# Half of an input loaded by an indirect gather issued ahead of a weight stream, with token blocks dealt anew to eight cores

## The chip, the cores and the metric

The kernel runs on all 8 cores of one Trainium2 chip. Every core executes the same program on its own inputs, without talking to the others. The time is device microseconds of the slowest core. A core has five engines with queues of their own: TensorE (PE, with its weight loads as PEld), VectorE (DVE), ScalarE (ACT), GpSimd (POOL) and SyncE (SP), which here only issues transfers. DMAs are issued from the queues of SP, ACT and POOL and are carried by 16 DMA engines per core. Semaphores order the work between engines.

## The reference

One layer of a streaming encoder on 256 tokens of width 2048, all float32:

```
h = layer_norm(x)
z = h @ w_in                                 # ssm input, q and kv latents, rope key, two gates
attn = chunk_causal_attention(q, k, v)       # multi-head latent attention, 16 heads, chunks of 64 tokens
ssm  = y * sigmoid(y @ w_glu), y = gelu(s5_ssm(u_ssm))           # recurrence forward in time
merged = sigmoid(g_attn) * (attn @ w_proj_attn) + sigmoid(g_ssm) * (ssm @ w_proj_ssm)
h = layer_norm(ALPHA * h + merged @ w_out)
expert = top-16 of 128 x 128 product keys, for each token and each of 8 heads
y = sum over experts of gate * gelu(h . u_tab[expert]) * v_tab[expert]
out = layer_norm(ALPHA * h + y)
```

Attention sees the tokens of the same chunk of 64 and of all chunks before; the recurrence sees all tokens before. So a token needs the first layer norm, the key and value latents and the SSM input of its past as well.

## The kernel before

**Tiling.** The 256 tokens are cut into 8 blocks of 32, one for each core. A core computes the results of its own 32 tokens, and recomputes what it needs of the past. For that the host lays out 256 places for each core (`context`): the tokens before its block, latest first, then for an even block the next 32 tokens, which belong to the same chunk of 64, and at the end its own 32. Places for which there is no token are rows of zeros. The places are put into two tiles of 128 partitions and 2048 columns: tile 0 of `x` holds places 96 to 223, tile 1 holds places 0 to 95 and the 32 own ones. Block b has rows for 32(b+1) places of tile 1 if b is below 3, and for all 128 from block 3 on. In the kernel before, core c works on block c, and both tiles are loaded whole, 1 MB each.

**The stream.** All weights come as a stream of units of 1 MB (128 partitions x 2048 columns; one, `kr`, is half of that) into a ring of 8 slots (`ring`), later of 14 (`extra`). The order of the units is written out by hand in `PLAN`, and every engine walks the same list `STEPS`. SP issues the units one after the other (L485); from the ninth unit on each one waits until TensorE has used the unit that held its slot before (`s_used`). Units named `ssm` and `kv` are multiplied with all 256 tokens (L1308, L1318: 16 matmuls of 512 columns), the others with the 32 own tokens (L1296: 8 matmuls).

**The start.** SP issues the two tiles of x (L468), the constants `early` (L469), unit 0 (L470), the SSM matrices `bc_in` (L471) and then seven more units. ACT issues the SSM parameters `prm` (L504). DVE clears two buffers (L884, L885), works out the SSM angles from `prm` (L827 to L837), and then takes the layer norm's statistics of tile 0 and tile 1, in this order (L892). From these follow the deviation (ACT, L496), the normalised x (L903 on DVE, L517 on ACT), 32 transposes on TensorE (L1267) and `hT` (L526), which every unit of the first stages needs. The first unit's products start behind it. After the normalisation DVE goes on with the powers of the SSM (`ssm_powers`, ending in the semaphore `s_pw`) and its matrices. GpSimd writes small constants at the start (L692 to L723, the unit matrix `ident` among them), waits for `s_pw`, and then doubles tables of powers without a break (L701 to L706), which TensorE transposes later (L1383).

**The experts.** At the end of the stream the top-k search finds 128 experts for each token. Their rows are gathered by GpSimd with indirect DMAs of 128 rows of 8 KB: 32 of `experts_u` (L788) and 32 of `experts_v` (L794). An expert drawn by more than one token of the core is fetched once from `experts_v`: the index of a repeated one is set out of bounds, and that row is left out of the transfer. DVE forms the dot products (L1170), and TensorE adds up the weighted rows of v (L1615) before the last norm. Each gather of v waits for a flag (L1213) that ACT, DVE and TensorE work out from comparisons of all picks.

The lines of the start on SP are:

```python
            for t in range(TT):
                sp.dma_start(x[:, t, :], a["x"][t]).then_inc(s_x[t], 16)
            sp.dma_start(early[:], a["early"]).then_inc(s_const, 16)
            sp.dma_start(ring[0][:], stream_unit(0)).then_inc(s_land[0], 16)
            sp.dma_start(bc_in[:], a["ssm_bc"]).then_inc(s_bc, 16)
```

Of the kernel before, what the change touches and what calls it, by code (L numbers as in the profile page):

```python
# [27 lines left out]
U32 = mybir.dt.uint32  # L28
# [4 lines left out]
P = 128  # L33
CORES = 8
T = 256
TO = T // CORES
TT = T // P
OWN = T - TO
D = 2048
# [193 lines left out]
def build(nc, a, out):  # L233
    with ExitStack() as ctx:
# [3 lines left out]
        def at(name, kib, shape, dt=F32, more=0):  # L238
            return nc.alloc_sbuf_tensor_at(name, shape, dt, offset=BASE + int(kib * 1024) + more)
# [117 lines left out]
        sum_w = at("sum_w", 168, [P, TILES, TO])  # L357
        sum_rows = [at("sum_rows0", 192, [P, 512]), at("sum_rows1", 214.5, [P, 512])]
        later = at("later", 217, [P, P])
        count = at("count", 217, [P, TILES, 3], F32, 512)  # L360
# [7 lines left out]
        s_acc = {"A": sem("sums_emptied_by_scalar"), "D": sem("sums_emptied_by_vector")}  # L368
        s_empty = {"A": sem("small_emptied_by_scalar"), "D": sem("small_emptied_by_vector")}
        s_x = [sem(f"x_landed{t}") for t in range(TT)]  # L370
        s_par, s_bc, s_const, s_late, s_q_g = (sem("ssm_params_landed"), sem("ssm_matrices_landed"),
# [93 lines left out]
        @block.sync  # L465
        def _(sp):
            for t in range(TT):
                sp.dma_start(x[:, t, :], a["x"][t]).then_inc(s_x[t], 16)  # L468
            sp.dma_start(early[:], a["early"]).then_inc(s_const, 16)  # L469
            sp.dma_start(ring[0][:], stream_unit(0)).then_inc(s_land[0], 16)  # L470
            sp.dma_start(bc_in[:], a["ssm_bc"]).then_inc(s_bc, 16)  # L471
            n = 0
            for u, (stage, b, p) in enumerate(UNITS):
                if UNIT_BEFORE[u] is not None:
                    sp.wait_ge(s_used, UNIT_BEFORE[u] + 1)
                elif HOME[u] == SLOTS - 1:
                    sp.wait_ge(s_bu, EIGHTS)
                elif HOME[u] >= RING:
                    sp.wait_ge(s_carry, SC)
                if u == 0:  # L480
                    n += 1
                elif stage == "kr":
                    sp.dma_start(unit_slot(u)[:, 0:KC * ROPE], a["kr"]).then_inc(s_land[HOME[u]], 16)
                else:
                    sp.dma_start(unit_slot(u)[:], stream_unit(n)).then_inc(s_land[HOME[u]], 16)  # L485
                    n += 1
            sp.wait_ge(s_rows, 2)
            sp.dma_start(out, res[:]).then_inc(s_outd, 16)
            sp.wait_ge(s_outd, 16)

        @block.scalar
        def _(act):
# [9 lines left out]


            act.dma_start(prm[:, 0:3, :], a["ssm_prm"]).then_inc(s_par, 16)  # L504
            act.wait_ge(s_par, 16)
# [184 lines left out]
        def _(pool):  # L690
            step = Chain(pool, s_pool)
            pool.iota(iota16[:], [[1, TOPK]], 0, 0, allow_small_or_imprecise_dtypes=True).then_inc(s_iota, 1)  # L692

# [104 lines left out]
        def _(dve):  # L798
# [58 lines left out]
            def ssm_matrices():  # L857
# [24 lines left out]
                dve.sem_inc(s_bb, 1)  # L882

            step(dve.memset(bb_rows[:], 0.0))  # L884
            step(dve.memset(c_blk[:], 0.0))  # L885
# [781 lines left out]


def context(core):

    first = TO * core
    places = np.full(T, -1)
    places[:first] = np.arange(first)[::-1]
    past = places >= 0
    places[OWN:] = np.arange(first, first + TO)
    if core % 2 == 0:
        places[OWN - TO:OWN] = np.arange(first + TO, first + 2 * TO)

    near = OWN - P
    order = np.concatenate([np.arange(near, OWN), np.arange(near), np.arange(OWN, T)])  # L1680
    return places[order], past[order]
# [62 lines left out]
```

## Time and profile before

| | |
|---|---|
| median of 3 runs | 600.9 us (599.2 to 600.93) |
| the profiled execution | 600.52 us |
| span of its slowest core (core 2) | 598.6 us |
| spans of all cores | 591.4 to 598.6 us |
| busy: TensorE, DVE, POOL, ACT | 74%, 44%, 34%, 30% of the span |
| bytes moved by DMA on core 2 | 196.79 MB, mean 329 GB/s |
| of it: queue of SP / gathers of POOL | 131.89 MB / 63.08 MB |

The span of a core goes from its first to its last instruction; the time of an execution is 1.92 us longer than the longest span. A profile divides the span into 40 slices and gives the share of each in which an engine, or the mean of the 16 DMA engines, was busy. Landing is the time from a DMA's issue to its completion as its semaphore shows it. An engine's idle time is put down to what released it.

### The profile page before, as it was taken

To read this page: it belongs to the slowest core of one execution; us is meant where nothing else is said; L and a number is where in the kernel's file an instruction comes from. 1 tells how busy PE (TensorE), PEld (TensorE's weight loads), DVE (VectorE), ACT (ScalarE), POOL (GpSimd) and SP (SyncE) were. 2 spreads that over 40 slices of the span, in tenths; PEclk is the share of its full clock that TensorE was granted. 3 is DMA by queue.
4 is the path that set the end of the run, shared out by engine and by line. 5 is a ranking of instruction groups with operands and counts; after the bars stand their busy time and mean duration, and the time that the engine had idled before them with its cause. 6 is when DMAs were issued, how large, how long until landed. Compare 5 with 4: busy or idle time off the path is not lost. (4 is left out here: it accounts for less than half of the span.)

```text
span 598.6 us, 7014 instructions; the slowest of 8 cores (591.4 to 598.6 us)
## 1 busy us (share of the span) xinstructions
PE 445.1 (74%) x2616; PEld 195.0 (33%) x2616; DVE 264.7 (44%) x776; ACT 180.8 (30%) x262; POOL 203.7 (34%) x250
## 2 busy tenths in 40 slices
PE   0799878999899979785766558676404665899994
PEld 0444333347454335362110012354301112234342
DVE  6840100038796110100000020677899999799302
ACT  3601213100311243211010002111198989396000
POOL 2199898800055100000000000033366668534310
PEclk9999989999799989799865657777557555899898
DMA  8999999999999999999999999999999999979993
GB/s 239 324 353 347 345 328 328 348 346 345 343 327 333 342 344 348 347 317 342 345 348 351 343 319 343 344 342 338 344 303 347 337 343 339 329 268 312 339 346 122
DMA packets 28180, 196.79 MB, mean 329 GB/s; under 512 B 3893, under 2 KB 4021, under 8 KB 4318
## 3 DMA queue, kind: packets, MB, share of 16 engines
q1 hardware_dynamic: 18432, 131.89, 64.8%
q0 software_dynamic: 9216, 63.08, 31.0%
q10 hardware_dynamic: 498, 1.37, 0.8%
q8 instruction: 21, 0.34, 0.3%
q14 instruction: 13, 0.11, 0.1%
HBM read 200.10 MB, written 0.26 MB: 335 GB/s over the span
## 5 line engine op out<-in xcount | busy, mean ns | idle before, releaser
L788 POOL DMA_INDIRECT extra<-in_experts_u,idx x16 | 27.0, 1687 | 193.7 <-DVEq L1159 176.5
L1577 PE MATMUL bank<-same,own_w 128*32 128x512 f32 (+2 forms) x288 | 60.7, 736 | 43.2 <-DVE own_w L1176 19.4
L1308 PE MATMUL bank<-ring,hT 128*128 128x512 f32 x128 | 58.0, 608 | 2.2 <-DMA ring<-in_stream 2.2
L675 ACT ACTIVATE same<-picks,pick_m 128x2048 f32<-128x2048 f32 (+13 forms) x34 | 49.9, 1496 | 18.0 <-PE bank L1577 17.8
L1296 PE MATMUL bank<-ring,hT 128*32 128x512 f32 x376 | 51.3, 650 | 5.3 <-DMA ring<-in_stream 4.7
L681 ACT ACTIVATE same<-same 128x2048 f32<-128x2048 f32 (+13 forms) x34 | 47.7, 1402 | 0.3
L915 DVE TENSOR_TENSOR ssm_m<-bank,bb_rows 128x512 f32<-128x512 f32 x16 | 10.3, 684 | 65.2 <-PE bank L1398 65.1
L1577 PEld LDWEIGHTS bank<-same,own_w 128*32 128x32 f32 x288 | 12.7, 124 | 80.0 <-issue 46.2
L1170 DVE SCALAR_TENSOR_TENSOR extra<-extra,h_rep 128x2048 f32<-128x2048 f32 x16 | 36.1, 2285 | 0.0
L1170 DVE SCALAR_TENSOR_TENSOR ring<-ring,h_rep 128x2048 f32<-128x2048 f32 x16 | 35.9, 2286 | 0.0
L794 POOL DMA_INDIRECT ring<-in_experts_v,rest_of x18 | 28.5, 1585 | 20.5 <-issue 8.6
L1308 PEld LDWEIGHTS bank<-ring,hT 128*128 128x128 f32 x128 | 24.4, 195 | 33.8 <-issue 32.3
L788 POOL DMA_INDIRECT ring<-in_experts_u,idx x16 | 23.7, 1481 | 29.5 <-issue 25.3
L496 ACT ACTIVATE dev<-dev 128x2 f32<-128x2 f32 (+2 forms) x5 | 1.0, 203 | 89.8 <-DVE dev L985 87.6
L761 POOL TENSOR_TENSOR xs<-z_own,turns 128x512 f32<-128x512 f32 x4 | 5.1, 1272 | 57.3 <-DVE z_own L972 57.3
L1296 PE MATMUL bank<-ring,mixT 128*32 128x512 f32 x72 | 16.5, 1009 | 10.1 <-DMA ring<-in_stream 9.4
L794 POOL DMA_INDIRECT extra<-in_experts_v,rest_of x14 | 14.5, 1039 | 27.7 <-DVE rest_of L1213 15.0
L588 ACT ACTIVATE powers<-bank 128x512 f32<-128x512 f32 x16 | 9.2, 597 | 42.0 <-PE bank L1383 42.0
L1069 DVE SCALAR_TENSOR_TENSOR res<-res,bank 128x512 f32<-128x512 f32 x1 | 0.7, 687 | 47.9 <-PE bank L1296 47.9
L544 ACT ACTIVATE part<-bank 128x512 f32<-128x512 f32 x13 | 7.7, 592 | 46.5 <-PE bank L1296 37.5
L1615 PE MATMUL bank<-extra,sum_w 128*32 128x512 f32 x112 | 20.8, 626 | 1.1 <-DMA extra<-in_experts_v,rest_of 1.1
L1615 PE MATMUL bank<-ring,sum_w 128*32 128x512 f32 x144 | 20.4, 647 | 1.0 <-DMA ring<-in_experts_v,rest_of 1.0
(338 smaller groups left out, 793.2 us busy)
## 6 DMA issues: line engine op xcount, KB each, us to landing
ring<-in_stream SPq DMA_DIRECT2D x93, 1024.0 KB, 22.7
extra<-in_stream SPq DMA_DIRECT2D x29, 1024.0 KB, 29.7
x<-in_x SPq DMA_DIRECT2D x2, 1024.0 KB, 8.8
bc_in<-in_ssm_bc SPq DMA_DIRECT2D x1, 1024.0 KB, 15.6
keysT<-in_keysT ACTq DMA_DIRECT2D x1, 1024.0 KB, 11.6
ring<-in_kr SPq DMA_DIRECT2D x1, 512.0 KB, 22.0
ring<-in_experts_v,rest_of POOLq DMA_INDIRECT x18, 12.3
extra<-in_experts_u,idx POOLq DMA_INDIRECT x16, 14.9
```

What stands on the lines that cost most here:

```text
L544: act.activation(part[n % 2][:], acc_of(stage, b)[:], ACT.Copy).then_inc(s_acc["A"], 1)
L588: act.activation(powers[:, 2 * k:2 * k + 2].rearrange("p s r k -> p (s r k)"), turn_bank(k)[:], ACT.Copy).then_inc(s_turned, 1)
L675: act.activation(same[q % SAME][:, c0:c1], picks[:, h0 + c0:h0 + c1], ACT.Square, bias=pick_m[:, n // PER, n % PER:n % PER + 1], scale=2.0 ...
L681: act.activation(same[q % SAME][:, c0:c1], same[q % SAME][:, c0:c1], ACT.Relu, bias=1.0, scale=-1.0, accum_out=count[:, n, 1 + y[1]:2 + y[ ...
L788: pool.indirect_dma_start(out=slot(g)[:], out_offset=None, in_=a["experts_u"], in_offset=at_).then_inc(s_gath[g % SLOTS], 16)
L794: pool.indirect_dma_start(out=slot(g)[:], out_offset=None, in_=a["experts_v"], in_offset=at_, bounds_check=NEXPERT - 1, oob_is_err=False). ...
L915: last = dve.tensor_tensor(m[c], v, b, ALU.mult)
L1170: dve.scalar_tensor_tensor(slot(g)[:], slot(g)[:], 1.0, h_rep[:], ALU.mult, ALU.mult, accum_out=dot[:, b, i // 4, i % 4:i % 4 + 1]).then_i ...
L1296: last = pe.matmul(o, source[stage](k), w[:, 512 * j:512 * (j + 1)], start=p == 0, stop=p == parts - 1)
L1308: last = pe.matmul(o[t][:], hT[:, 4 * p + j, t * P:(t + 1) * P], w[:, 512 * j:512 * (j + 1)], start=p == 0 and j == 0, stop=p == 3 and j == 3)
L1577: last = pe.matmul(bub[h][32 * j:32 * (j + 1), c:512], own_w[:, n, :], same[PIECE[n, h] % SAME][:, 512 * j + c:512 * (j + 1)], start=n == ...
L1615: last = pe.matmul(acc[0][TO * c:TO * (c + 1), :], sum_w[:, n, :], slot(g)[:, 512 * c:512 * (c + 1)], start=False, stop=n == TILES - 1)
```

## The change

Tile 1 of x is no longer laid out by the host and loaded whole. Each core gets all 256 rows of x in their natural order (`x_far`) and a column of 128 row numbers (`places`), as floats, in which a place without a token has the number 1024. ACT issues the load of this column ahead of `prm`. DVE clears tile 1 of x, as its first instruction. GpSimd, ahead of everything else it does, waits for the column, turns it into integers, waits for the cleared tile, and issues an indirect DMA that gathers the rows by their numbers; numbers over 255 are out of bounds, and their rows stay zero. Then it raises `s_asked`.

SP issues tile 0 (`x_near`), the constants and the SSM matrices, and then waits for `s_asked` before it issues unit 0 and the rest of the stream. The SSM matrices thereby go ahead of unit 0.

The blocks are dealt to the cores in another order: cores 0 to 7 work on blocks 0, 3, 4, 7, 1, 2, 5, 6. The host puts the results back in order. Tile 0 is still loaded whole, with its zeros.

```diff
+        place_f = at("place_f", 217, [P, 1])
+        place = at("place", 217, [P, 1], U32, 64)
...
+        s_place, s_clear, s_asked = sem("places_landed"), sem("far_x_cleared"), sem("far_x_asked_for")
...
         @block.sync
         def _(sp):
-            for t in range(TT):
-                sp.dma_start(x[:, t, :], a["x"][t]).then_inc(s_x[t], 16)
+            sp.dma_start(x[:, 0, :], a["x_near"]).then_inc(s_x[0], 16)
             sp.dma_start(early[:], a["early"]).then_inc(s_const, 16)
+            sp.dma_start(bc_in[:], a["ssm_bc"]).then_inc(s_bc, 16)
+            sp.wait_ge(s_asked, 1)
             sp.dma_start(ring[0][:], stream_unit(0)).then_inc(s_land[0], 16)
-            sp.dma_start(bc_in[:], a["ssm_bc"]).then_inc(s_bc, 16)
...
+            act.dma_start(place_f[:], a["places"]).then_inc(s_place, 16)
             act.dma_start(prm[:, 0:3, :], a["ssm_prm"]).then_inc(s_par, 16)
...
             step = Chain(pool, s_pool)
+
+            pool.wait_ge(s_place, 16)
+            step(pool.tensor_copy(place[:], place_f[:]))
+            pool.wait_ge(s_clear, 1)
+            at_ = bass.IndirectOffsetOnAxis(ap=place[:, 0:1], axis=0)
+            pool.indirect_dma_start(out=x[:, 1, :], out_offset=None, in_=a["x_far"], in_offset=at_, bounds_check=T - 1,
+                                    oob_is_err=False).then_inc(s_x[1], 16)
+            pool.sem_inc(s_asked, 1)
             pool.iota(iota16[:], [[1, TOPK]], 0, 0, allow_small_or_imprecise_dtypes=True).then_inc(s_iota, 1)
...
+            dve.memset(x[:, 1, :], 0.0).then_inc(s_clear, 1)
             step(dve.memset(bb_rows[:], 0.0))
...
+BLOCK = (0, 3, 4, 7, 1, 2, 5, 6)
...
-    for core in range(CORES):
+    for core in BLOCK:
         places, past = context(core)
         some = places >= 0
-        xc = np.zeros((T, D), np.float32)
+        xc = np.zeros((P, D), np.float32)
...
-        xc[some], rope[some] = rows[places[some]], turns[places[some]]
+        xc[some[:P]], rope[some] = rows[places[:P][some[:P]]], turns[places[some]]
...
-            "x": xc.reshape(TT, P, D),
+            "x_near": xc,
+            "x_far": np.ascontiguousarray(rows),
+            "places": np.ascontiguousarray(np.where(some, places, 4 * T)[P:].astype(np.float32).reshape(P, 1)),
...
-    parts = np.stack([r.results[c]["out"] for c in range(CORES)]).reshape(CORES, 4, TO, 512)
+    parts = np.stack([r.results[BLOCK.index(b)]["out"] for b in range(CORES)]).reshape(CORES, 4, TO, 512)
```

## Rows read from the trace of the kernel before

**Rows 1.** All cores: span from first to last instruction, granted TensorE clock.
```profile
core 0: 596.8 us, clock 0.825
...
core 2: 598.6 us, clock 0.826
...
core 6: 595.7 us, clock 0.823
core 7: 591.4 us, clock 0.817
```

**Rows 2.** Core 2, 40 slices of the span: busy tenths of the DMA engines.
```profile
DMA  8999999999999999999999999999999999979993
```

**Rows 3.** Core 2, stretches: PE, PEld, DVE, ACT, POOL busy; granted clock, DMA share, GB/s.
```profile
2.00:9.00 7.00, 0.00 (x0) 0.00 (x0) 2.86 (x3) 0.71 (x2) 2.33 (x8) 1.00 0.94 262
9.00:16.00 7.00, 0.00 (x0) 0.00 (x0) 6.69 (x19) 3.14 (x5) 0.00 (x0) 1.00 0.97 301
30.00:60.00 30.00, 30.00 (x115) 12.48 (x117) 7.54 (x13) 1.68 (x3) 28.43 (x31) 1.00 1.01 350
120.00:240.00 120.00, 111.25 (x749) 56.97 (x742) 59.26 (x167) 27.20 (x50) 20.57 (x22) 0.96 1.00 341
```

**Rows 4.** The same view from 520 to 540 us, of cores 2, 6, 7.
```profile
520.00:540.00 20.00, 18.69 (x147) 6.92 (x139) 15.61 (x47) 15.63 (x17) 6.89 (x7) 1.00 0.84 283
...
520.00:540.00 20.00, 18.60 (x146) 6.93 (x143) 17.23 (x55) 17.31 (x19) 6.35 (x7) 1.00 0.87 289
...
520.00:540.00 20.00, 18.61 (x146) 7.54 (x144) 18.40 (x64) 18.15 (x23) 9.19 (x10) 1.00 0.94 344
```

**Rows 5.** Core 2, DMA issues: count, KB each, median us from issue to landing.
```profile
out<-res SPq DMA_DIRECT2D x1, 256.0 KB, 2.0
...
prm<-in_ssm_prm ACTq DMA_DIRECT2D x1, 48.0 KB, 7.8
```

**Rows 6.** Core 2, timeline (start us, us, instruction): the first gather.
```profile
387.60 1.18 POOL L788 DMA_INDIRECT extra<-in_experts_u,idx  x1 [176.51 <-DVEq L1159]
```

**Rows 7.** Core 2, timeline of the first 27 us: issues, memset, statistics, transposes, tables.
```profile
0.75 0.86 SPq L468 DMA_DIRECT2D x<-in_x  x2
...
1.25 1.76 DVE L884 MEMSET bb_rows<- 128x2048 f32 x1 [1.25 <-PEq L1735]
...
2.13 1.23 SPq L470 DMA_DIRECT2D ring<-in_stream  x1
...
4.53 0.15 POOL L723 MEMSET powers<- 128x32 f32 x1
...
8.92 0.19 DVE L802 TENSOR_TENSOR prm<-prm 128x32 f32<-128x32 f32 x1 [3.65 <-ACT prm L506]
...
10.59 4.84 DVE L892 BATCH_NORM_STATS2 stats<-x 128x6 f32<-128x512 f32 x8
...
18.89 4.75 PE L1267 MATMUL bank<-eyes,x 128*128 128x128 f32 x28 [18.89 <-ACT x L517]
...
24.47 1.07 PE L1296 MATMUL bank<-ring,hT 128*32 128x512 f32 x8
...
26.49 0.23 POOL L701 TENSOR_TENSOR tab_m<-powers,lam_pw 128x16 f32<-128x16 f32 x1 [21.81 <-DVEq L855]
```

**Rows 8.** Core 2, line L468, the two tiles of x: issues, and their landing.
```profile
L468 SPq DMA_DIRECT2D x<-in_x x2: 382/401/420, 0.8 to 1.2; - x2
...
DMA to landing us min/median/max: 7.6/8.8/10.1
```

**Rows 9.** Core 2, line L788, the gathers of u: landing.
```profile
DMA to landing us min/median/max: 12.1/14.9/17.8
```

**Rows 10.** Core 2, timeline of TensorE from 30 to 125 us.
```profile
33.53 14.00 PE L1308 MATMUL bank<-ring,hT 128*128 128x512 f32 x32
...
93.93 0.66 PE L1383 MATMUL bank<-eyes,powers 128*128 128x128 f32 x4 [1.46 <-POOLq L728]
```

**Rows 11.** Core 2, line L485, the units issued at 47.6 and at 114.7 us: landing.
```profile
DMA to landing us min/median/max: 8.9/8.9/8.9
...
DMA to landing us min/median/max: 10.5/10.5/10.5
```

## The prediction

> **What bounds the kernel now.** I read the view of all cores first. The slowest, core 2, takes 598.6 us, cores 0 and 6 take 596.8 and 595.7, and core 7, the first, 591.4 [rows 1]. The profiled execution took 600.52 us, so 1.92 us lie around its span; the median of the three runs is 600.9, and my sum is made against 600.52. Then the line of DMA shares: nine tenths or more in 37 of 40 slices, with exceptions at the start, once near 530 us, and at the end [rows 2]. From 120 to 240 us core 2 moves 341 GB/s with its DMA engines busy all the time [rows 3]. So the kernel is bound by its 196.8 MB, and 1 MB of stream (1.049 million bytes) costs 1.05/0.341 = 3.1 us. A change therefore pays or costs through three things only: bytes not moved, time in which the engines have nothing to move, and the tail after the last byte. The dip near 530 us is the exception: core 2 moves 283 GB/s there, core 7 344 [rows 4]; that is 61 GB/s x 20 us = 1.2 MB, or 3.6 us, because gathers of v wait for flags. Core 6 is as slow there (289), so this is part of why cores 2 and 6 end late.
>
> **The bytes.** Rows of the second tile of x that exist number 32(b+1) for blocks b = 0, 1, 2 and 128 for blocks 3 to 7 (from `context`: up to 96 past rows and 32 own ones). The gather skips 96, 64 and 32 rows of 8 KB on three cores, 0.79, 0.52 and 0.26 MB, or 2.3, 1.5 and 0.8 us at 341 GB/s. Five cores save nothing. In the new dealing they are cores 1, 2, 3, 6 and 7 (blocks 3, 4, 7, 5, 6), and of those core 2 is the slowest of before.
>
> How far one core's saving reaches the others no row shows. The Trainium skill (HBM Reference, Specifications (TRN2)) says that two cores share one memory domain of about 716 GB/s; twice the 341 GB/s is 682, which fits, and by it the savings stay in the pairs 0/1 and 4/5. The sum is the same by either reading, as core 2 is in neither.
>
> **The start of the stream.** Before, SP tells x, the constants, unit 0, the SSM matrices and seven more units within about 8 us, and the engines always have work. After, unit 0 waits for `s_asked`: nothing of the stream is issued until GpSimd has issued the gather, and behind that wait on SP stand all the units. The chain, on core 2:
> - `places` is issued on ACT ahead of `prm`, 128 pieces on the same queue. `prm` itself landed 7.8 us after its issue at 0.76 [rows 5], at 8.6. `places` lands between 2.8 (the 2.0 us that a lone transfer, the result's 256 KB, took at the end [rows 5]) and 8.6. I take 8.0, near prm's, as it runs beside the same first megabyte of x.
> - GpSimd copies one column (its small operations take 0.2 us) and issues the gather: 1.18 us for the first of the kernel [rows 6]. With two semaphores that is 8.0 + 0.4 + 1.2 = 9.6.
> - SP then issues unit 0; from SP's first issue at 0.75 [rows 7] to the first bytes takes about 1.3 us (none before 2.0; the rate below is counted from there), so unit 0 flows from 11.0.
> - Meanwhile x's first tile and the SSM matrices, with small pieces 2.15 MB, flow from 2.0 us at 262 GB/s [rows 3] until 10.2.
>
> The engines are idle 0.8 us at most, nothing if the gather's bytes come at once, and 1.4 us if `places` lands at 8.6; with 2.8 nothing. I take 0.4 us, and it is no term of its own, as will be seen. GpSimd's preamble (iota, the unit matrix, four memsets), queued behind the two waits, was done at 4.7 us and shifts to about 13; its first reader is TensorE at 18.9, and GpSimd itself is next needed at 26.5 [rows 7]. The memset of x's second tile adds 1.76 us (that of `bb_rows` has the same shape) on DVE, which sat idle 3.65 us waiting for `prm` [rows 7]; without that cover it would cost its 1.76 us. `prm`, one place later on its queue, is covered by the next step.
>
> **The second tile lands later.** It was issued at 1.2 us and landed 10.1 us later, at 11.3 [rows 8]. DVE read it from 13.0 (the fifth of eight statistics that start at 10.59 and take 4.84 us [rows 7]). Now it flows beside unit 0, piece by piece: 2 x 1.05 MB at 301 GB/s [rows 3] are 7.0 us, less 0.4 us for its lead, so 10.2 + 6.6 = 16.8. Bounds: alone on the engines it needs 3.5 us and lands at about 14.0. If it queues behind issued stream as the expert gathers do, it lands 12.1 to 14.9 us after its issue at 8.4 [rows 9], at 20.5 to 23.3. I take 16.8, since no stream is queued at its issue. Its statistics, and all that follows from them (deviation, transposes, hT, the first unit's products at 24.47, DVE's tables, GpSimd's powers at 26.49 [rows 7]), move by 16.8 - 13.0 = 3.8 us (bounds 1.0 and 7.5 to 10.3).
>
> The Trainium skill (DMA: Bandwidth & Descriptors, Queues, rings and completion order) says that an engine changes queues only after a whole packet of some 9 to 17 descriptors. By that the gather's eight rows per engine would pass in one turn ahead of unit 0, and the sum would be the second rival's. The row of `prm` speaks against it: eight pieces per engine took 7.8 us beside x.
>
> **What covers the delay.** Eight units lie in the ring, so the stream runs on while TensorE waits. From 24.5 to 47.5 us TensorE is always busy [rows 3, 7]: three units of the SSM projection, 7 us each (two of them, 32 matmuls, take 14.00 us [rows 10]), hold their slots. The unit that the third frees is told at 47.6 us and lands 8.9 us later [rows 11]; this is the thinnest place. On a dry queue a unit would land in about 6.6 us: x's first tile took 7.6, of which 1.05/0.262 = 4.0 are transfer, which at the 350 GB/s of a full stream are 3.0. So 8.9 - 6.6 = 2.3 us of backlog are left there. Bounds: 1.3 if a dry unit takes 7.6, and 4.6 by the lone 256 KB in 2.0 us with 2.3 us more for the other 768 KB. A shift of 3.8 leaves the engines dry for 3.8 - 2.3 = 1.5 us. An idle at the start moves the stream as well and so widens this margin by as much; that is why only the larger of the two counts. The next thin place is at 114.7 us, landing 10.5 us after issue [rows 11], 3.9 us of backlog. GpSimd's powers, which TensorE awaits at 93.9 us [rows 10], shift there by the full 3.8 us, less than 3.9 + 1.5: nothing is added.
>
> After that the stream is the bound and the loss stays. **Sum**: 600.52 + 1.5 = 602.0 us, or 0.25% more. A measurement of this kernel can tell about 0.3%, 1.8 us, from no change. The bounds give 600.5 (1.0 - 4.6, below zero) to 606.7 (7.5 - 1.3) at the near end of the queued case, 609.5 at the far one.
>
> **Rivals.**
> - *The gather queues behind the stream* (slower). SP hears only that the gather was issued, not that its bytes move; if hardware-made descriptors of units 0 to 7 reach the engines first, the gather waits as the expert gathers do [rows 9]. Shift 7.5, loss 7.5 - 2.3 = 5.2 us: 605.7. It decides from a landing of 17.1 us on, where the loss passes 1.8 us. For it: no expert gather landed under 12.1 us. Against it: those were issued into a full ring of units, this one ahead of all of them. It shades into the forecast.
> - *The delay is covered* (no change). The gather passes in one turn or ahead of unit 0, lands near 14, shift 1.0, under 2.3: the stream never runs dry, and the slowest core saves nothing: 600.5. If savings reach all cores, 1.57 MB/8/0.341 = 0.6 us less: 599.9.
> - *The dealing moves the tail* (faster). If the dip near 530 us belongs to block 2, it goes to core 5, which gives back 0.8 us and, with 96 rows, waits less. The slowest is then a core of today's 595.7 with the loss of 1.5: 597.2 + 1.9 = 599.1; covered, 597.6. For it: cores 2 and 6 are slow there and core 7 is not [rows 4]. Against it: the work in that stretch is the same on every block but for the rows drawn, and no row ties the dip to a block.
> - *The change doesn't do what it says* on blocks 3 to 7, which have no row to skip. This is certain, and in the sum.
>
> **Chances.** Forecast 0.50 (its own range 600.7 to 603.4), queued gather 0.18, covered 0.20, moved tail 0.12. Slower by over 0.3% is beyond 602.3 on this execution (602.7 against the median): all of the queued case and 0.22 of the forecast, 0.40. Faster by over 0.3%: most of the moved tail, and runs that differ, 0.12. Within: 0.48. Range 599.0 to 606.0: below it lies part of the moved tail, above it the far half of the queued case.
>
> **What would show it.** In the profile after: `places` landing near 8 us; SP's issue of unit 0 near 9.7 instead of 2.1; the second tile landing near 16.8, TensorE's first transpose near 22.7 instead of 18.9; the third SSM unit freed near 51, and after it one slice with a few per cent less moved; 0.79, 0.52 and 0.26 MB less on cores 0, 4 and 5. I am wrong if transposes begin before 21, if DMA shares show no gap near 50 us, or if the slowest core is one of 0, 4, 5.

## The result, and the profile after

The changed kernel takes 611.2 us (median of 10 runs) beside 600.9 for the kernel before: a ratio of 1.016, 95% interval 1.013 to 1.0189, or 9.6 us slower. The ratio leaves out one of the ten runs, of 621.69 us, in which the cores of one die ran at a lower clock. The forecast was 602.0 with a range up to 606. The profiled execution of after took 609.01 us, 8.5 more than the 600.52 of before.

The view of all cores of after:

```profile
core 0: 603.6 us, clock 0.821
...
core 2: 602.2 us, clock 0.833
core 3: 607.1 us, clock 0.837
core 4: 603.7 us, clock 0.826
core 5: 602.7 us, clock 0.818
```

The slowest is core 3 (block 7). Cores 0, 4 and 5, which gather 32, 64 and 96 rows, move 0.79, 0.52 and 0.26 MB less than a full tile, as forecast, and none of them is in front of core 2, which gathers all. The granted clock is as before [rows 1]. The page, core 3, its DMA shares and rates in 40 slices of 15 us:

```profile
DMA  6995999999999999999999999999999999989994
GB/s 204 324 326 204 289 335 349 344 348 341 322 330 347 340 347 343 320 344 343 343 349 338 321 349 344 346 343 332 322 344 339 341 343 337 321 286 309 335 346 165
```

Before, every slice from the second on was nine tenths or more until 530 us [rows 2]. Now the first has six and the fourth five; behind 75 us the picture is the old one. So the loss arises in the first 75 us. The timeline of core 3 (start, us, instruction, the idle before it and what ended it):

```profile
0.75 0.41 ACTq L507 DMA_DIRECT2D place_f<-in_places  x1
...
9.12 0.19 POOL L698 CAST place<-place_f 128x1 uint32<-128x1 f32 x1 [8.67 <-DMA place_f<-in_places]
...
10.07 0.33 SPq L474 DMA_DIRECT2D ring<-in_stream  x1
10.26 1.15 POOL L701 DMA_INDIRECT x<-in_x_far,place  x1 [0.95 <-POOL place L698]
10.44 4.55 SPq L488 DMA_DIRECT2D ring<-in_stream  x7
...
24.15 2.47 DVE L905 BATCH_NORM_STATS2 stats<-x 128x6 f32<-128x512 f32 x4 [10.15 <-DMA x<-in_x_far,place]
...
30.08 4.83 PE L1280 MATMUL bank<-eyes,x 128*128 128x128 f32 x28 [30.08 <-ACT x L521]
```

Two things are to be seen. SP issues unit 0 at 10.07, 0.19 us *before* the gather's own row begins, though the raise of `s_asked` stands behind the gather in GpSimd's code. And DVE waits 10.15 us for tile 1, whose statistics begin at 24.15, where they began at 13.0 on core 2 of before [rows 7]; TensorE's first transpose comes at 30.08. The landing of the gather (L701) on the same core, counted from the start of its row:

```profile
DMA to landing us min/median/max: 13.9/13.9/13.9
```

The stretches of core 3 (PE, PEld, DVE, ACT, POOL busy; clock, DMA share, GB/s):

```profile
9.00:16.00 7.00, 0.00 (x0) 0.00 (x0) 3.94 (x12) 3.37 (x6) 4.67 (x13) 1.00 0.75 248
16.00:24.00 8.00, 0.00 (x0) 0.00 (x0) 0.00 (x0) 0.00 (x0) 0.00 (x0) 1.00 0.99 313
...
44.00:48.00 4.00, 4.00 (x16) 1.61 (x9) 3.83 (x7) 0.00 (x0) 3.69 (x7) 1.00 0.69 195
48.00:52.00 4.00, 4.00 (x10) 1.72 (x10) 0.58 (x2) 0.00 (x0) 3.69 (x7) 1.00 0.86 350
52.00:56.00 4.00, 4.00 (x11) 1.73 (x10) 0.00 (x0) 0.00 (x0) 3.77 (x6) 1.00 0.75 272
56.00:60.00 4.00, 4.00 (x23) 1.75 (x25) 0.00 (x0) 0.60 (x1) 3.84 (x4) 1.00 0.00 0
60.00:64.00 4.00, 4.00 (x37) 1.74 (x30) 0.00 (x0) 0.65 (x2) 3.92 (x3) 1.00 0.67 195
```

From 44 to 64 us the DMA engines miss 0.31 + 0.14 + 0.25 + 1.00 + 0.33 of 4 us each, 8.1 us, while TensorE is busy throughout. For most of this time it works on the second and third SSM unit:

```profile
44.71 14.00 PE L1321 MATMUL bank<-ring,hT 128*128 128x512 f32 x32
```

They hold their slots of the ring, SP has no free slot to fill (between 36 and 70 us it waits 19.9 us for products of SSM units), and the engines run out of work. This is the thin place that the prediction named, where the least work is queued ahead of the engines. From 9 to 16 another quarter of 7 us, 1.8 us, is missing.

Why the gather lands so late shows in its bytes. The view of the queues of core 3 from 10.2 to 16 us and from 16 to 24 us (queue, kind, packets, MB, share; q0 carries the gathers, q1 what SP issued):

```profile
q1 hardware_dynamic: 185, 1.35, 74.9%
...
q1 hardware_dynamic: 199, 1.46, 59.6%
q0 software_dynamic: 144, 1.05, 39.4%
```

For 5.8 us after the gather began only SP's transfers flow. Then the gather's 1.05 MB go beside 1.46 MB of stream and need nearly the whole 8 us.

### The profile page after: what moved, and what is told of

It is laid out like the page before. It is cut to its first block and busy times, and to the rows that moved or that the text cites. A ratio compares the mean times of both kernels' runs of the same rounds, so it can differ in the third digit from the quotient of the medians.

```text
span 607.1 us, 7020 instructions; the slowest of 8 cores (602.2 to 607.1 us)
## 1 busy us (share of the span) xinstructions
PE 443.1 (73%) x2616; PEld 191.7 (32%) x2616; DVE 266.7 (44%) x777; ACT 180.7 (30%) x262; POOL 198.0 (33%) x252
## 5 line engine op out<-in xcount | busy, mean ns | idle before, releaser
L800 POOL DMA_INDIRECT extra<-in_experts_u,idx x16 | 22.0, 1376 | 195.9 <-DVEq L1172 175.4
L1321 PE MATMUL bank<-ring,hT 128*128 128x512 f32 x128 | 59.5, 621 | 1.4 <-DMA ring<-in_stream 1.4
L928 DVE TENSOR_TENSOR ssm_m<-bank,bb_rows 128x512 f32<-128x512 f32 x16 | 10.3, 684 | 64.9 <-PE bank L1411 64.7
L1321 PEld LDWEIGHTS bank<-ring,hT 128*128 128x128 f32 x128 | 24.8, 199 | 34.8 <-issue 33.9
L800 POOL DMA_INDIRECT ring<-in_experts_u,idx x16 | 25.3, 1582 | 31.1 <-issue 29.0
L806 POOL DMA_INDIRECT ring<-in_experts_v,rest_of x18 | 23.6, 1310 | 23.3 <-issue 12.5
L1280 PE MATMUL bank<-eyes,x 128*128 128x128 f32 x32 | 5.5, 345 | 30.2 <-ACT x L521 30.1
L1309 PE MATMUL bank<-ring,mixT 128*32 128x512 f32 x72 | 17.4, 1061 | 10.3 <-DMA ring<-in_stream 9.5
L806 POOL DMA_INDIRECT extra<-in_experts_v,rest_of x14 | 16.0, 1144 | 27.1 <-issue 12.6
L1628 PE MATMUL bank<-extra,sum_w 128*32 128x512 f32 x112 | 19.8, 599 | 2.3 <-DMA extra<-in_experts_v,rest_of 2.3
## 6 DMA issues: line engine op xcount, KB each, us to landing
bc_in<-in_ssm_bc SPq DMA_DIRECT2D x1, 1024.0 KB, 10.4
ring<-in_experts_v,rest_of POOLq DMA_INDIRECT x18, 13.6
```

Of the source, the lines that this page charges most:

```text
L800: pool.indirect_dma_start(out=slot(g)[:], out_offset=None, in_=a["experts_u"], in_offset=at_).then_inc(s_gath[g % SLOTS], 16)
L806: pool.indirect_dma_start(out=slot(g)[:], out_offset=None, in_=a["experts_v"], in_offset=at_, bounds_check=NEXPERT - 1, oob_is_err=False). ...
L928: last = dve.tensor_tensor(m[c], v, b, ALU.mult)
L1309: last = pe.matmul(o, source[stage](k), w[:, 512 * j:512 * (j + 1)], start=p == 0, stop=p == parts - 1)
L1321: last = pe.matmul(o[t][:], hT[:, 4 * p + j, t * P:(t + 1) * P], w[:, 512 * j:512 * (j + 1)], start=p == 0 and j == 0, stop=p == 3 and j == 3)
L1628: last = pe.matmul(acc[0][TO * c:TO * (c + 1), :], sum_w[:, n, :], slot(g)[:, 512 * c:512 * (c + 1)], start=False, stop=n == TILES - 1)
```

## The experiments

The theory behind the first of them: the change is slow because tile 1 lands late, everything behind it shifts, and past 2.3 us of shift the stream runs dry at the thin place. Rivals: the new dealing, the hold on the stream by itself, the gather as an instruction, and something other than the late tile.

**The dealing alone.** The kernel before with `BLOCK` in its two loops on the host.

> The kernel before, with only the dealing of the blocks changed (cores 0 to 7 work on blocks 0, 3, 4, 7, 1, 2, 5, 6). Theory of the late tile: the loss of the change comes from tile 1 of x landing late, so the dealing alone costs nothing, 599 to 603 us beside 600.9. Rival, the dealing: neighbouring cores or a die get a worse mix of blocks, and at least 5 of the 10 us are found here, 606 us or more, with no later first transpose.

Measured: 0.9969 (0.9934 to 1.0003). First transposes lie at 17.6 to 20.4 us, median 18.8. The dealing costs nothing; whether it gains up to 0.7% the interval leaves open.

**The hold alone.** After, without the gather and the memset; the host lays out tile 1 and SP loads it whole behind tile 0. The column, its conversion and SP's wait stay.

```diff
             sp.dma_start(x[:, 0, :], a["x_near"]).then_inc(s_x[0], 16)
+            sp.dma_start(x[:, 1, :], a["x_far"]).then_inc(s_x[1], 16)
...
-            pool.indirect_dma_start(out=x[:, 1, :], out_offset=None, in_=a["x_far"], in_offset=at_, bounds_check=T - 1,
-                                    oob_is_err=False).then_inc(s_x[1], 16)
```

> The change without its gather: tile 1 is loaded whole by SP right behind tile 0, the row numbers are loaded and turned into integers as in the change, and SP still waits for GpSimd's word before it issues unit 0; the dealing is the new one, DVE's memset of tile 1 is left out. Theory of the late tile: x, the constants and the SSM matrices, 3.2 MB, keep the DMA engines busy until 12 to 13 us, unit 0 is issued at 8 to 10, so the hold is covered and the time is 599 to 603 us; first transpose at 18 to 20 us. Rival, the hold: the stream starts 8 us later and all of it is lost, 606 to 610 us.

Measured: 1.0029 (0.9998 to 1.0059). But the first transposes came at 20.7 to 24.6, not as early as expected. Core 3's timeline says why:

```profile
10.16 0.19 POOL L699 CAST place<-place_f 128x1 uint32<-128x1 f32 x1 [9.71 <-DMA place_f<-in_places]
...
14.26 0.23 ACT L511 ACTIVATE prm<-prm 128x32 f32<-128x32 f32 x1 [11.29 <-DMA prm<-in_ssm_prm]
```

`prm`, one place later on ACT's queue and beside two tiles of x, is first read at 14.26, and DVE works on it before any statistics. So the run holds a small cost of its own, and the hold alone is at most some tenths of a per cent.

**Tile 1 late, without gather, hold or dealing.** The kernel before, with the dense load of tile 1 moved behind units 0 and 1 (`late_1`) or 0 to 3 (`late_3`, with a 3 in the place of the 1):

```diff
-            for t in range(TT):
-                sp.dma_start(x[:, t, :], a["x"][t]).then_inc(s_x[t], 16)
+            sp.dma_start(x[:, 0, :], a["x"][0]).then_inc(s_x[0], 16)
...
+                if u == 1:
+                    sp.dma_start(x[:, 1, :], a["x"][1]).then_inc(s_x[1], 16)
```

> The kernel before, with no gather, no hold and the old dealing; only the whole load of tile 1 is issued behind units 0 and 1 and the SSM matrices instead of second. Its bytes then end after 5.3 MB, at about 20 us instead of 11. Theory of the late tile: the statistics of tile 1 start at about 20 instead of 13, everything behind shifts by 7 us, 2.3 us are covered, and the stream runs dry once for 4 to 6 us around 45 to 60 us: 605 to 607 us. Both rivals (hold, dealing): neither is in this kernel, 600.9 us.

> As the last, but tile 1 is issued behind units 0 to 3, so its bytes end after 7.4 MB, at 26 to 27 us. Theory of the late tile: shift 13 to 14 us, loss 10 to 12 us, 611 to 613 us, as much as the change cost, though nothing of the change is in it; each microsecond of shift beyond 2.3 costs one. Both rivals: 600.9 us.

Measured: 1.010 (1.0043 to 1.0157) and 1.0225 (1.0171 to 1.0279), with first transposes at 27.0 to 28.4 and 33.0 to 34.8. The rates of the page in 40 slices, `late_1`, then `late_3`:

```profile
GB/s 234 340 318 221 302 337 340 338 337 340 328 335 329 337 337 343 329 337 330 341 340 336 335 335 338 342 337 324 336 325 331 332 339 337 326 339 306 334 343 96
```

```profile
GB/s 249 337 250 205 271 330 342 336 341 340 328 328 337 333 339 335 326 345 332 335 343 339 328 341 330 346 338 300 331 332 331 337 333 339 332 331 325 339 336 79
```

The hole of after, in the fourth slice, is there with the start of the stream untouched, and it grows with the delay. The late tile alone makes it.

**No hold.** After without SP's wait and without `s_asked`.

```diff
-            sp.wait_ge(s_asked, 1)
...
-            pool.sem_inc(s_asked, 1)
```

> The change with SP's wait for GpSimd taken out: the stream is issued behind the SSM matrices at about 2 us, and the gather joins it 6 to 8 us later. Theory of the late tile: the gather's rows pass between those of a stream that is already queued, so tile 1 lands at least as late as in the change (20 to 25 us) while the stream itself starts earlier; the hold is worth its own 0 to 0.6% and no more: ratio to before 1.010 to 1.020. Rival, the hold: without it the loss is gone, 0.997 to 1.003. Second rival, the order: the hold does keep the way free for the gather, and without it tile 1 lands 5 us later still, 1.022 to 1.03.

Measured: 1.0136 (1.0108 to 1.0164). The gathers land 11.0 to 13.0 us after their start, where after has 11.5 to 14.4. With the whole ring issued ahead of it the gather is no later: the hold, as it was written, buys the gather nothing.

**The gather alone on the engines.** Is the long landing the gather's own latency or the stream beside it? SP waits until tile 1 has landed:

```diff
-            sp.wait_ge(s_asked, 1)
+            sp.wait_ge(s_x[1], 16)
```

> The kernel after, with SP waiting until tile 1 has landed instead of until its gather has been issued: behind tile 0 and the constants the gather is alone on the DMA engines, and no stream unit is in front of it. Theory A, the gather's own latency is about 5 us from issue to first bytes, whatever is queued: it lands 8 to 10 us after its issue (after: 11.5 to 14.4, prediction 7.6, which counted its transfer beside unit 0 and no latency of its own); first transposes at 23 to 26. The stream then starts at 18 to 20 us, so the engines idle some 6 to 8 us at the start, and that is the loss: ratio 1.009 to 1.015. Theory B, the 5 us are the queue of stream units ahead of it: it lands 5 to 6.5 us after its issue, first transposes at 20 to 22, idle 3 us: ratio 1.002 to 1.007.

Measured: 1.0035 (1.0016 to 1.0054), a landing of 4.1 to 7.0 us after the start, first transposes at 19.7 to 22.3. The ratio, the landing and the transposes are nearer theory B; only the idle at the start, some 5.8 us on core 3 between 9 and 20, is nearer A. (The prediction's landing was 8.4 us after the issue, from 8.4 to 16.8, not the 7.6 of the expectation.) Core 3, timeline, then the queues from 9.3 to 12.6 and from 12.6 to 16.1 us:

```profile
9.33 1.15 POOL L701 DMA_INDIRECT x<-in_x_far,place  x1 [0.95 <-POOL place L698]
...
16.35 0.33 SPq L474 DMA_DIRECT2D ring<-in_stream  x1
...
16.36 2.47 DVE L905 BATCH_NORM_STATS2 stats<-x 128x6 f32<-128x512 f32 x4 [2.61 <-DMA x<-in_x_far,place]
22.29 5.66 PE L1280 MATMUL bank<-eyes,x 128*128 128x128 f32 x32 [22.29 <-ACT x L521]
```

```profile
q1 hardware_dynamic: 61, 0.37, 27.1%
...
q0 software_dynamic: 144, 1.05, 82.4%
```

Alone, the gather's bytes begin 3.4 us after its start on core 3 and need 3.3 us; in after it was 5.8 and 7.8. Over the cores they begin 1.7 to 3.4 us after the start alone, and 4.5 to 5.9 us in after. So of 13.9 us half go with the stream beside it. Why the first bytes are later when other transfers are under way stays open. The kernel that starts the stream 6 us *later* (16.35 on core 3 instead of 10.07) is 1.2% *faster*: no slice behind the second is thin any more.

**The column first.** After with `places` issued by SP, ahead of tile 0, instead of by ACT.

> The change with one load moved: the row numbers go out on SP's queue ahead of tile 0 of x, not on ACT's queue beside it. Theory of the late tile: they land near 3 us instead of 6.4 to 8.3 after their issue at 0.75, everything in the chain to the gather moves up by 4 to 5 us, tile 1 lands at 16 to 19 us and the stream is let go at about 4 us: shift of the first transpose 4 to 7 us instead of 8 to 12, ratio to before 1.003 to 1.009. If the loss were in the gather itself (its way through the engines, not its start): ratio stays at 1.013 or above.

Measured: 1.0051 (1.0035 to 1.0068). Core 3:

```profile
2.84 0.19 POOL L698 CAST place<-place_f 128x1 uint32<-128x1 f32 x1 [2.39 <-DMA place_f<-in_places]
...
3.84 0.33 SPq L475 DMA_DIRECT2D ring<-in_stream  x1
4.03 1.15 POOL L701 DMA_INDIRECT x<-in_x_far,place  x1 [1.00 <-POOL place L698]
...
16.77 2.47 DVE L905 BATCH_NORM_STATS2 stats<-x 128x6 f32<-128x512 f32 x4 [4.39 <-DMA x<-in_x_far,place]
```

The same 512 bytes are converted at 2.84 instead of 9.12, and two thirds of the loss go. The column also changes its queue here, from ACT's to SP's; which of the two moves matters was not separated. The landing stays as slow (12.1 to 14.1), and SP is again let go 0.19 us ahead of the gather.

**Both, and the SSM matrices.** `places_alone` is the column first and the wait for the landing; `bc_behind` moves the SSM matrices back behind unit 0 besides.

> The kernel after with both of its late steps mended: the column of places goes first on SP's queue (as in places_first, where it landed 2.0 to 2.4 us after its issue), and SP holds the stream until tile 1 has landed (as in gather_alone, where the gather landed 4.3 to 7.0 us after its issue). Theory, the loss of after is the sum of a late column and of a gather queued behind stream, and an idle of the engines at the start costs its own length and no more: the gather is issued near 4, beside tile 0, and lands at 10 to 12; first transposes at 17 to 19.5, as before; unit 0 is issued at 10 to 12 and the engines idle 1 to 2 us: ratio 0.998 to 1.004. Rival, something else in the change costs (the hold, the dealing, the memset, the gather itself): ratio 1.005 or more though the first transposes are as early as before.

> places_alone with the SSM matrices issued behind unit 0, as in the kernel before, so that only tile 0 and the small constants are ahead of the gather. In places_alone the gather landed 8.7 to 12.0 us after its issue, beside 2.1 MB issued before it, and the engines of its slowest core were idle from 16 to 19 us and a third idle from 12 to 16: some 4.3 us, which is its loss of 0.68%. Theory, the loss is the idle at the start, and the gather is late by the bytes that were issued ahead of it: with 1 MB less ahead it lands 5 to 8 us after its issue, at 9.5 to 13, first transposes at 16 to 19.5, idle 2 to 3 us: ratio 1.001 to 1.005. Rival, the remainder is the gather, the memset or the dealing itself: ratio 1.006 or more as in places_alone, with the stream 3 us earlier.

Measured: 1.0068 (1.0043 to 1.0093) and 1.0041 (1.0022 to 1.0059). Mending both did not add up, and the first expectation missed: with the gather issued at 4 us, tile 0 and the SSM matrices, 2.1 MB, are still ahead of it, and it lands at 13 to 17, hardly sooner than in `gather_alone`. Its bytes begin 4.9 to 5.7 us after the gather's start, and 2.1 to 3.3 in `bc_behind`, where 1 MB less is ahead: it is not only the stream that holds them up. The second expectation held but for the idle, 3.6 us instead of 2 to 3. Stretches of the slowest core, `places_alone`, then `bc_behind`:

```profile
12.00:16.00 4.00, 0.00 (x0) 0.00 (x0) 0.39 (x1) 1.23 (x1) 0.00 (x0) 1.00 0.67 229
16.00:19.00 3.00, 0.00 (x0) 0.00 (x0) 2.14 (x4) 0.00 (x0) 0.00 (x0) 1.00 0.01 3
```

```profile
8.00:12.00 4.00, 0.00 (x0) 0.00 (x0) 3.57 (x10) 2.56 (x5) 2.08 (x7) 1.00 0.78 263
12.00:16.00 4.00, 0.00 (x0) 0.00 (x0) 3.36 (x10) 0.79 (x2) 0.00 (x0) 1.00 0.31 109
```

What remains is idle time of the engines while SP waits: 4.3 us in the one (loss 0.68%, 4.1 us), 3.6 in the other (0.41%, 2.5 us), whose transposes at 17.5 to 18.7 are those of before. Neither has a hole later. The gap does not always cost its own length: core 3 of `gather_alone` has 5.8 us of it and the kernel loses 2.1. Where the rest is regained was not tried.

**All rows gathered.**

```diff
-            "places": np.ascontiguousarray(np.where(some, places, 4 * T)[P:].astype(np.float32).reshape(P, 1)),
+            "places": np.ascontiguousarray(np.where(some, places, 0)[P:].astype(np.float32).reshape(P, 1)),
```

> The kernel after, in which a place without a token gathers row 0 instead of none, so that all eight cores gather 128 rows (the empty places then hold row 0 and not zeros, and the results of the first three blocks differ). Theory, the rows left out save nothing that the slowest core sees, as the five cores of blocks 3 to 7 gather 128 rows anyway: the same as after, ratio 1.013 to 1.019 to the kernel before; cores 0, 4 and 5 move 0.79, 0.26 and 0.52 MB more and their gathers land 0 to 2 us later. Rival, the bytes left out relieve the chip's memory for all: 0.1 to 0.3% slower than after.

Measured: 1.0124 (1.0083 to 1.0164), a little under the expected band and overlapping with after's own interval; landing 11.5 to 14.8. The rows that are left out save nothing that can be seen in the time; on the three cores that gain rows the landing is 0.4 to 2.3 us later than in after.

**The order of the units.** If the thin place is the three SSM units in a row, lighter units ahead of them should cover the late tile.

```diff
-q_lat ssm gate ssm*2 bb gate q_lat gate*2 bb*2 ssm gate*2 row gate*3 bb turn gate turn*2 gate*2
+q_lat gate*4 q_lat ssm*3 bb*3 ssm gate*2 row gate*3 bb turn gate turn*2 gate*2
```

It ran with after, with `places_first`, and with the kernel before as the control.

> The change, with the same units in another order at the start of the plan: q_lat, four gates, q_lat, then the SSM units (before: q_lat, ssm, gate, ssm, ssm, gate, q_lat, two gates, ssm). Gather, hold and dealing are untouched, tile 1 lands as late as before. Theory of the late tile: the short units free six slots of the ring within 6 us of the first product instead of two, so the stream has 4 to 5 us more backlog when the 7 us units come; the loss falls by 4 to 5 us, ratio to before 1.007 to 1.011, with the first transpose as late as in the change. Rivals: the order of the units has nothing to do with it, ratio stays at 1.013 to 1.019.

> Both last edits together, for a version that gives nothing away: shift of the first transpose 4 to 7 us, all of it under the backlog of the new order. Theory of the late tile: the stream never runs dry, ratio to before 0.997 to 1.003; the bytes left out on three cores show on those cores at most. If bytes left out reach all cores: 0.996 to 0.999.

> The kernel before, with the plan's start reordered as in reorder_after (the four gate units ahead of the SSM units) and nothing else changed: tile 1 lands as early as before. Theory of a second thin place (the reorder does remove the first dry stretch near 45 to 60 us, and then GpSimd's late tables, which TensorE awaits near 93 us, make a second one near 115 us): with the tables as early as before there is neither, TensorE's wait for GpSimd's tables stays under 4 us, and the DMA share is full from 40 to 130 us: ratio 0.997 to 1.004. Rival, the reorder costs by itself (SSM units of 7 us bunched without light ones between them use up the backlog): ratio 1.008 or more, with a stretch of low DMA share between 60 and 130 us though first transposes start at 17.5 to 20.

Measured: 1.0143 (1.0107 to 1.0179), 1.0144 (1.0125 to 1.0162) and, for the control, 1.0074 (1.0047 to 1.0102). All three missed the cover theory: the order costs by itself, if a little less than the 1.008 that its rival named. Core 0, stretches of the control, then of `reorder_after`, and TensorE's waits in the latter:

```profile
65.00:70.00 5.00, 5.00 (x16) 2.01 (x18) 0.00 (x0) 0.00 (x0) 4.30 (x13) 1.00 0.32 116
70.00:75.00 5.00, 5.00 (x42) 1.28 (x41) 2.11 (x3) 0.60 (x1) 4.69 (x7) 1.00 0.71 179
```

```profile
45.00:60.00 15.00, 15.00 (x37) 6.63 (x36) 2.90 (x6) 0.00 (x0) 14.02 (x19) 1.00 1.00 338
...
65.00:70.00 5.00, 5.00 (x13) 2.26 (x12) 0.00 (x0) 0.00 (x0) 4.92 (x3) 1.00 0.67 241
70.00:75.00 5.00, 5.00 (x33) 1.15 (x36) 2.11 (x3) 0.60 (x1) 4.35 (x11) 1.00 0.33 113
...
125.00:130.00 5.00, 5.00 (x30) 1.75 (x32) 0.00 (x0) 0.60 (x1) 4.31 (x7) 1.00 0.58 223
```

```profile
PE bank L1396 <- POOLq L740: 5.4, 1, 5.4
```

The hole at 45 to 60 us is gone, as meant. The fourth SSM unit now follows the three with no light unit between, and the hole comes back at 65 to 75 us, in the control too. Near 130 us there is a second one, behind a wait of 5.4 us for GpSimd's tables. `places_reorder` has twice the control's loss. Its profiled execution shows what the slowest core had: the stretch from 60 to 80 us of core 0, then of core 3.

```profile
60.00:80.00 20.00, 19.84 (x67) 7.84 (x70) 2.10 (x3) 2.32 (x4) 18.17 (x35) 0.81 0.49 149
...
60.00:80.00 20.00, 18.97 (x111) 7.81 (x109) 2.11 (x3) 4.56 (x8) 18.17 (x34) 1.00 0.94 301
```

On core 0 the granted clock is 0.81, between its two levels, and the three SSM units took 26.78 us; on core 3, at the upper level of 1.00 (2.4 GHz), they took 20.84. The engines of core 0 miss 0.51 of 20 us, 10.2, those of core 3 only 1.2, and their spans are 615.4 and 604.1 us. In all four executions the slowest core's mean clock was 0.775 to 0.792, in the control's 0.803 to 0.835. So the size of the hole went with the clock here; why the clock was lower stays open.

**The tables late.** This tests the second thin place by itself. The kernel before, with GpSimd held up for 10.9 us:

```diff
             pool.wait_ge(s_pw, 1)
+            step(pool.memset(tab_m[0][:], 0.0))
+            for _ in range(5):
+                step(pool.tensor_tensor(tab_m[0][:], tab_m[0][:], tab_m[0][:], ALU.mult))
```

> The kernel before, in which GpSimd does six idle instructions on its scratch tile between the wait for the powers and the doubling of the tables, a memset and five multiplies of 128x1024 at about 1.9 us: 10 to 11 us of delay, as long as the late tile 1 delays them in after. Tile 1, TensorE's start and the stream's order are untouched. Theory of two thin places: the stream stays full at 45 to 60 us, TensorE waits 10 to 13 us for GpSimd near 93 us, and behind the 3.9 us of backlog that the prediction found at 114.7 us the engines run dry for 6 to 8 us between 105 and 130 us: ratio 1.008 to 1.014. Rival, the ring covers the tables' delay and only the first thin place counts: ratio within 1.000 to 1.003, no dip.

Measured: 1.0125 (1.0094 to 1.0157), 7.5 us (5.7 to 9.5). Core 7, TensorE's waits (sum, times, longest), then stretches:

```profile
PE bank L1386 <- POOLq L731: 18.6, 2, 11.7
```

```profile
105.00:110.00 5.00, 4.47 (x20) 2.48 (x20) 0.00 (x0) 2.88 (x4) 4.02 (x17) 0.50 0.57 221
...
115.00:120.00 5.00, 5.00 (x18) 2.18 (x20) 0.00 (x0) 0.27 (x1) 4.37 (x12) 1.00 0.35 138
120.00:125.00 5.00, 5.00 (x18) 2.01 (x11) 0.00 (x0) 0.32 (x1) 4.29 (x15) 1.00 0.84 247
125.00:130.00 5.00, 5.00 (x27) 1.81 (x29) 0.00 (x0) 0.60 (x1) 4.53 (x10) 1.00 0.43 174
```

The second thin place is real, and the prediction's backlog fits: 10.9 - 3.9 = 7.0 us.

## Why the prediction was wrong, point by point

**The landing of tile 1 is the step that failed.** "I take 16.8, since no stream is queued at its issue." The statistics of tile 1 began at 19.8 to 24.15 over the cores, around the queued case's 20.5 to 23.3. The premise was wrong twice. SP was released at 10.07, before the gather began at 10.26, so unit 0 was in fact issued first. And the sum "10.2 + 6.6" lets the gather's bytes flow from 10.2, 1.8 us after an issue at 8.4. On core 3 they began at 16.0, 5.8 us after an issue at 10.26. Of the 7.4 us between 16.8 and 24.15, 1.9 are the later issue, 4.0 the longer wait for the first bytes, 1.2 the sharing (6.6 us forecast, 7.8 measured), and 0.3 the end of the landing. The rows of the expert gathers [rows 9], 12.1 to 17.8 us, were the better guide, and the argument "those were issued into a full ring" against them did not hold: `no_hold` is such a ring, and its gathers land in the same time as after's.

On the early release, the trace agrees with the Trainium skill (Perfetto Trace Analysis, DMA Instruction — SWDGE (GPSIMD)): the sequencer is ready for its next instruction once the gather has been pushed into a wait queue, before the gather runs, and the row of such a DMA ends when its last descriptor is written, not when data has moved. Here the release came 0.19 us before that row.

**The cover held, within some 2 us.** The prediction took 2.3 us of backlog at the first thin place, so the loss is the shift less 2.3. The table has the median first transpose of the eight cores, its shift against the 18.8 us of `deal_only`, and the measured ratio as us of its own kernel before, for the runs in the old order of units that delay TensorE's start and let the stream go before tile 1 has landed:

| | first transpose | shift - 2.3 | measured |
|---|---|---|---|
| hold_only | 22.6 | 1.5 | 1.8 (-0.1 to 3.6) |
| places_first | 23.35 | 2.2 | 3.1 (2.1 to 4.1) |
| no_hold | 27.5 | 6.4 | 8.3 (6.6 to 10.0) |
| late_1 | 27.8 | 6.7 | 6.1 (2.6 to 9.5) |
| late_3 | 33.75 | 12.7 | 13.7 (10.4 to 16.9) |
| after | 28.35 | 7.2 | 9.6 (7.8 to 11.4) |
| all_rows | 29.55 | 8.4 | 7.5 (5.0 to 9.9) |

For shifts from 3.8 to 15 us the rule holds within 2.4 us, mostly on the low side; for after it lies just outside the interval, and the median core is not the slowest. From core 2 of before to core 3 of after, the slowest of each, the statistics of tile 1 move by 24.15 - 13.0 = 11.15; less 2.3 that is 8.85 us, and the execution is 8.5 longer. (Against core 3 of before, where they began near 11.9, the shift is 12.2.) So the queued rival was nearest to what happened: the gather waited, and then shared the engines with the stream. The 7.5 us of shift that it was priced with were the near end of its bounds; the far end, 10.3 us, gives 608.5 with the same 2.3, and the profiled execution took 609.01. The 609.5 of the prediction takes 1.3.

**The column** landed at 7.1 to 9.1 us over the cores, where 8.0 was taken and 8.6 was the bound, and unit 0 went out at 10.07 on core 3, forecast 9.6. The idle at the start was mis-sized: on core 3 the engines miss 1.8 us from 9 to 16 us, and 1.5 from 2 to 9 where core 2 of before misses 0.4 [rows 3]; 0.4 was taken and at most 1.4 allowed. That it is no term of its own is not shown: with the hole of 8.1 us they miss 11.4 in all, and the loss is 8.5 to 9.6.

**The second thin place** "adds nothing": right for after. Core 3 no longer waits for the tables, cores 0 and 7 wait 2.7 and 3.0 us, and the DMA share stays at 0.96 or more from 100 to 140 us on every core. `tables_late` fits the 3.9 us behind it.

**The dealing and the bytes left out**: for the dealing without a loss the prediction's rival named 597.6, 2.9 us less; `deal_only` measured 1.9 less (from 4.0 less to 0.2 more), which neither shows nor refutes it. The saved bytes show nowhere in the kernel's time, as forecast for the slowest core.

**`prm` behind the column** was costed at nothing, "covered by the next step". In after that holds, since tile 1 is later still; in `hold_only` it does not. The memset of tile 1 is covered as forecast: behind it DVE still waits 2.41 us for `prm` on core 3.

**The packet rule.** The Trainium skill (DMA: Bandwidth & Descriptors, Queues, rings and completion order) has an engine drain a packet of some 9 to 17 descriptors before it turns to another queue; by that the gather's eight rows per engine would have passed in one turn. The rows here speak against it: 1.05 MB of gather and 1.46 MB of stream shared 8 us, and alone the same 1.05 MB passed in 3.3. Whether the turns were shorter, or the gather's descriptors came a few at a time, no run here tells.

**The chances.** The queued case got 0.18 though the only rows of a gather spoke for it. The range ended in its near half.

## What to carry to other kernels

A wait that is released by the *issue* of a gather bought it nothing here. Holding the stream until the gather has landed, or putting the small index load in front of the megabytes, took most of the loss away. But no version with a gather came below the dense load of before: the best, `gather_alone`, is at 1.0035. In a kernel bound by its stream, price a late input as its shift less the backlog at the thinnest place, and look for the next thin place before calling a repair done: lighter units moved ahead only carried the hole from 45 to 65 us. Bytes saved on three of eight cores did not show in the time beside a latency that all eight pay.

## What was not expected of the hardware

A semaphore raised behind an indirect DMA on GpSimd was seen by SP 0.19 us before the DMA's own row began, in after and in `places_first` alike. A load of 512 bytes on ACT's queue was in use 8.4 us after its issue beside 1 MB of x (0.75 to 9.12), and on SP's queue 2.1 us after it ahead of that megabyte (0.75 to 2.84), both on core 3. Beside the stream a gather of 32 rows landed 11.6 us after its start on core 0 and one of 128 rows 13.9 us on core 3: a quarter of the rows saves little of it (core 0 with all 128, in `all_rows`, took 13.6). With nothing of the stream beside them the two took 4.3 and 7.0 us.
